# Sparse attention in a two-layer trunk: block choice moved to the end of the compressed stage and into the low-part score product

### Which function is being tuned?

```python
def nsa_mixer(x, w_in, cmp_pe, cmp_w1, cmp_w2, w_out):   # 16 heads in 4 groups, head width 64
    ...
    s_cmp = jnp.einsum('btghd,bngd->bghtn', q, kcmp) * scale      # 63 compressed blocks
    p_cmp = masked_softmax(s_cmp, cmp_mask)     # a row with all masked gives zeros
    o_cmp = jnp.einsum('bghtn,bngd->btghd', p_cmp.astype(vcmp.dtype), vcmp)
    imp = jnp.einsum('bghtn,nj->bgtj', p_cmp, cmp_to_slc_weights(n_cmp, n_slc))
    ...
    score = jnp.where(valid, imp + jnp.where(forced, FORCE_SCORE, 0.0), -FORCE_SCORE)
    _, sel = lax.top_k(score, n_sel)            # 8 of 16 blocks of 64 keys, per token and group
    ...                                         # for each block of 128 queries:
        s_s = jnp.einsum('bqghd,bgqkd->bghqk', qblk, kg) * scale  # chosen blocks only
        p_s = masked_softmax(s_s, smask).astype(vg.dtype)
        o_s = jnp.einsum('bghqk,bgqkd->bqghd', p_s, vg)
        ...                                     # o_w: the same over a window of 512 keys
    o = (gates[..., 0:1] * o_cmp + gates[..., 1:2] * o_slc + gates[..., 2:3] * o_win).astype(x.dtype)
    return o.reshape(B, T, NSA_HEADS * DH) @ w_out
```

### Which lines change?

- `selT` gets 32 rows for each group (16 blocks and 16 rows of zeros). The product with `onehot` is gone. For query tiles 4 to 7 of the selected branch, the second score product takes queries from `qS_choice` and keys from `kS_choice`: 64 rows hold the high query against the low key, 32 of the other 64 hold the choice against ones at the block's keys, and the rest are zeros. The product of low query and low key is not made there.
- ScalarE fills them per group: `choice_k` with six copies, `choice_q` with two, `choice_rows` with four. GpSimd clears the free rows and marks the blocks once, beside heads 6 to 13. The low part of the keys is written over `kT`, in place of `kS_lo`.
- The copies for query tiles 4 to 7 stand from head 16 of a group on, not 24.
- In the projection stage the making of `onehot` and the multiplication with `open_mask` for tile 0 are gone; the largest of tile 0 is held at -1e29 or more in its place. `select` follows the whole loop of VectorE, which also takes over two of ScalarE's four last key copies.

```diff
--- before
+++ after
@@ -38,7 +38,7 @@
-FORCE, NEG = 1.0e4, -1.0e30
+FORCE, NEG, NOTHING_OPEN = 1.0e4, -1.0e30, -1.0e29
...
         first = 4 + 2 * c
         if n == 2:
             act.wait_ge(self.key_w_ready, 4)
-        for g in range(2):
+        for g in range(2 if n < 3 else 1):
             for rows in range(2):
                 last = self.nc.scalar.activation(self.nsa.kT[64 * rows:64 * rows + 64, which, 2 * c + g, :],
                                                  pair(self.chip.banks[64 * g:64 * g + 64, first:first + 2, :]), ACT.Copy)
+        last.then_inc(self.key_kept, 1)
+
+    def keep_last_key(self, dve):
+
+        dve.wait_ge(self.key_done, 4)
+        dve.wait_ge(self.key_w_ready, 4)
+        for rows in range(2):
+            last = self.nc.vector.tensor_copy(self.nsa.kT[64 * rows:64 * rows + 64, 1, 3, :], pair(self.chip.banks[64:P, 6:8, :]))
         last.then_inc(self.key_kept, 1)
...
-            if t == 0:
-
-                pool.wait_ge(expd, s + 1)
-                nc.gpsimd.tensor_tensor(view, view, open_mask[:, :, 0:NCMP].broadcast_to([P, HEADS, NCMP]),
-                                        ALU.mult).then_inc(masked, 1)
...
+            if ORDER[s] == 0:
+                then(nc.vector.tensor_scalar(top[:, b, :], top[:, b, :], NOTHING_OPEN, None, ALU.max))
...
-            if ORDER[s] == 0:
-                dve.wait_ge(masked, 1)
-            else:
-                dve.wait_ge(expd, s + 1)
+            dve.wait_ge(expd, s + 1)
...
-                    last = nc.vector.match_replace(sel[:, x, g, :], best[:, x, g, :], score[:, x, g, :], 1e30)
+                    last = nc.vector.match_replace(sel[:, x, g, 0:NSLC], best[:, x, g, :], score[:, x, g, :], 1e30)
             then(last)
-            nc.vector.tensor_scalar(sel[:], sel[:], 1e29, NEG, ALU.is_lt, ALU.mult).then_inc(chosen, 1)
+            nc.vector.tensor_scalar(sel[:, :, :, 0:NSLC], sel[:, :, :, 0:NSLC], 1e29, NEG, ALU.is_lt, ALU.mult).then_inc(chosen, 1)
...
         for s in range(NT + 2):
             if s < NT:
@@ -2124,8 +2120,8 @@
                 invert(s - 1)
             if 0 <= s - 2 < CHOICES:
                 weigh(s - 2)
-            if s - 2 == CHOICES - 1:
-                select()
+        select()
+        proj.keep_last_key(dve)
...
     qS = chip.at("att_q", 36, [P, HPG, T], F32R)
     kS_hi = chip.at("att_k_hi", 52, [P, 2, T], F32R)
-    kS_lo = chip.at("att_k_lo", 60, [P, 2, T], F32R)
+    k_lo_at = chip.at("att_k_lo", KT_AT, [P, 2, GROUPS, T], F32R)
+    kS_choice = [chip.at(f"att_k_choice{a}", 60 + 4 * a, [P, T], F32R) for a in range(2)]
+    qS_choice = chip.at("att_q_choice", CHOICE_AT, [P, HPG, T - FIRST_SEL * P], F32R)
+    CHOICE = slice(FIRST_SEL * P, T)
...
+            def choice_k(part):
+                columns = slice(PARTS[part][0] * P, PARTS[part][1] * P)
+                act.wait_ge(k_lo, g * len(PARTS) + part + 1)
+                for a in range(2):
+                    half = slice(64 * a, 64 * a + 64)
+                    last = nc.scalar.activation(kS_choice[a][half, columns], k_lo_at[half, SLC, g, columns], ACT.Copy)
+                last.then_inc(k_choice, 1)
+
+            def choice_q(a):
+                rows = slice(64 * a, 64 * a + 64)
+                nc.scalar.activation(qS_choice[rows, a:HPG:2, :], nsa.qT[rows, 2 * g:2 * g + 2, tokens],
+                                     ACT.Copy, scale=SCALE).then_inc(q_choice, 1)
+
+            def choice_rows(a):
+                if g == 0 and a == 0:
+                    act.wait_ge(zeroed, 4)
+                other = 64 - 64 * a
+                chosen = nsa.selT[SEL_ROWS * g:SEL_ROWS * (g + 1), CHOICE]
+                for h in range(a, HPG, 2):
+                    last = nc.scalar.activation(qS_choice[other:other + SEL_ROWS, h, :], chosen, ACT.Copy)
+                last.then_inc(q_choice, 1)
+
             if p == 0 and g:
                 return [(0, lambda: round_q(0)), (1, lambda: round_q(1)), (3, round_k), (5, round_v)]
-            return [(0, lambda: round_q(0)), (1, round_k), (2, lambda: round_q(1)), (3, round_v)]
+            first = [(0, lambda: round_q(0)), (1, round_k), (2, lambda: round_q(1)), (3, round_v)]
+            if p == 1:
+                return first + [(4, lambda: choice_k(0)), (5, lambda: choice_k(1))]
+            if p == 2:
+                return (first + [(4, lambda: choice_k(2))] + [(5 + a, lambda a=a: choice_q(a)) for a in range(2)]
+                        + [(7 + a, lambda a=a: choice_rows(a)) for a in range(2)])
+            return first
 
         for _, step in high_parts(0, 0):
             step()
         for b in range(2):
             act.wait_ge(nsa.p_cmp_stored[b], 16 * (NT // 2))
-        beside_head = {at + x: step for (g, p), at in steps_at(57, (3, 24)).items() for x, step in high_parts(g, p)}
+        beside_head = {at + x: step for (g, p), at in steps_at(57, (3, 16)).items() for x, step in high_parts(g, p)}
...
         def low_k(g, p):
             tokens = slice(PARTS[p][0] * P, PARTS[p][1] * P)
             pool.wait_ge(k_hi, g * len(PARTS) + p + 1)
-            nc.gpsimd.tensor_tensor(kS_lo[:, :, tokens], nsa.kT[:, :, g, tokens], kS_hi[:, :, tokens].bitcast(F32),
+            nc.gpsimd.tensor_tensor(k_lo_at[:, :, g, tokens], nsa.kT[:, :, g, tokens], kS_hi[:, :, tokens].bitcast(F32),
                                     ALU.subtract).then_inc(k_lo, 1)
 
-        beside_head = {at + (3 if p == 0 else 1): (g, p) for (g, p), at in steps_at(57, (3, 24)).items()}
+        def clear_keys(a):
+
+            nc.gpsimd.memset(kS_choice[a][64 - 64 * a:P - 64 * a, :].bitcast(F32), 0.0).then_inc(zeroed, 1)
+
+        def clear_queries(a):
+
+            nc.gpsimd.memset(qS_choice[64 - 64 * a:P - 64 * a, a:HPG:2, :].bitcast(F32), 0.0).then_inc(zeroed, 1)
+
+        def mark_blocks(a):
+
+            pool.wait_ge(zeroed, 4)
+            at = kS_choice[a][64 - 64 * a:64 - 64 * a + SEL_ROWS, :].rearrange("r (j k) -> r j k", k=SLC_LEN)
+            nc.gpsimd.affine_select(out=at, in_=at.bitcast(F32), compare_op=ALU.not_equal, fill=1.0, base=0,
+                                    pattern=[[-1, NSLC], [0, SLC_LEN]], channel_multiplier=1).then_inc(blocks_marked, 1)
+
+        constants = {6: (lambda: clear_queries(0), zeroed, 1), 8: (lambda: clear_queries(1), zeroed, 2),
+                     9: (lambda: clear_keys(0), zeroed, 3), 10: (lambda: clear_keys(1), zeroed, 4),
+                     12: (lambda: mark_blocks(0), blocks_marked, 1), 13: (lambda: mark_blocks(1), blocks_marked, 2)}
+
+        beside_head = {at + (3 if p == 0 else 1): (g, p) for (g, p), at in steps_at(57, (3, 16)).items()}
...
+                if m in constants:
+                    pool.wait_ge(scaled, m + 1)
+                    make, done, count = constants[m]
+                    make()
+                    pool.wait_ge(done, count)
...
-        beside_head = {at + x: step for (g, p), at in steps_at(57, (3, 24)).items() for x, step in low_parts(g, p)}
+        beside_head = {at + x: step for (g, p), at in steps_at(57, (3, 16)).items() for x, step in low_parts(g, p)}
...
             if J in need:
                 pe.wait_ge(q_lo, need[J] * 2 + 2)
                 pe.wait_ge(k_lo, need[J] + 1)
+                if i == FIRST_SEL:
+                    pe.wait_ge(k_choice, 3 * (g + 1))
+                    pe.wait_ge(q_choice, 4 * (g + 1))
+                    pe.wait_ge(blocks_marked, 2)
             q = qS[:, h, i * P:(i + 1) * P]
+            if choice:
+                q_low, k_low = qS_choice[:, h, (i - FIRST_SEL) * P:(i - FIRST_SEL + 1) * P], kS_choice[h % 2]
+            else:
+                q_low, k_low = q, k_lo_at[:, branch, g, :]
             for c, at in enumerate(range(lo, hi, HALF)):
                 end = min(at + HALF, hi)
                 out = banks[:, slot_banks(m)[0] + c, 0:end - at]
                 diagonal = end == hi
                 oldest = branch == WIN and c == 0 and i >= WINDOW // P
                 nc.tensor.matmul(out, q, kS_hi[:, branch, at:end], start=True, stop=False)
-                last = nc.tensor.matmul(out, q, kS_lo[:, branch, at:end], start=False,
-                                        stop=not (diagonal or oldest or choice))
-                if choice and at < i * P:
-                    width = min(end, i * P) - at
-                    last = nc.tensor.matmul(out[:, 0:width], nsa.selT[:, i * P:(i + 1) * P], nsa.onehot[:, g, at:at + width],
-                                            start=False, stop=not diagonal)
+                last = nc.tensor.matmul(out, q_low, k_low[:, at:end], start=False, stop=not (diagonal or oldest))
                 if oldest:
                     last = nc.tensor.matmul(out[:, 0:P], chip.ident_bf[:], chip.too_old[:], start=False, stop=not diagonal)
```

More of the change, by code:

```diff
@@ L1639, in _ @@
         last.then_inc(summed, 1)
-FT_AT, KT_AT, V_AT, SEL_AT, ONEHOT_AT, VC_AT = 68, 116, 148, 164, 166, 174
+FT_AT, KT_AT, V_AT, SEL_AT, CHOICE_AT, VC_AT = 68, 116, 148, 164, 166, 174
+SEL_ROWS = 32
```

(33 more changed lines are left out.)

### What does the profiler show before the change?

How to read it: one execution, slowest core, us unless ns; L and a number is a source line. 1 busy time by engine, 2 the same in 40 slices (tenths; PEclk the granted TensorE clock), 3 DMA queues, 4 the chain that set the end, 5 groups by cost and what they waited for, 6 DMA issues and landing times. The chain is left out here.

```text
span 3012.6 us, 36136 instructions
## 1 busy us (share of the span) xinstructions
PE 2823.7 (94%) x13510; PEld 2265.2 (75%) x13510; DVE 1515.9 (50%) x1876; ACT 1347.2 (45%) x2083; POOL 1282.2 (43%) x776
## 2 busy tenths in 40 slices
PE   7999698989989799999999799999998999999998
PEld 5898466666657688888787587788777788887877
DVE  2005778788766555544555311321465455555544
ACT  3223677677755544444343322311354444443332
POOL 1304534343434566665444222011433766663532
PEclk9999899999999999999999899999999999999999
DMA  3101100000014222222545211433643222223553
GB/s 143 42 29 42 32 6 10 8 10 8 8 66 146 72 93 79 81 83 91 193 138 193 92 62 59 156 122 115 227 158 128 78 84 84 81 80 129 178 179 122
DMA packets 122954, 279.39 MB, mean 93 GB/s; under 512 B 41954, under 2 KB 58658, under 8 KB 115746
## 3 DMA queue, kind: packets, MB, share of 16 engines
q1 hardware_dynamic: 122788, 277.18, 27.3%
HBM read 216.39 MB, written 60.75 MB: 92 GB/s over the span
## 5 line engine op out<-in xcount | busy, mean ns | idle before, releaser
L663 POOL TENSOR_TENSOR ffn_down_w_lo<-ffn_down_raw_w,ffn_down_w_hi 128x1024 fp32r<-128x1024 f32 x88 | 213.4, 2428 | 293.3 <-ACT ffn_down_w_hi L530 293.1
L1189 PE MATMUL banks<-seven,up_z_hi 128*128 128x512 f32 x1056 | 326.7, 390 | 10.7 <-ACT up_h_v L997 8.8
L702 DVE TENSOR_TENSOR ffn_down_p_lo<-ffn_down_raw_p,ffn_down_p_hi 128x512 fp32r<-128x512 f32 x88 | 207.3, 2362 | 194.5 <-ACT ffn_down_p_hi L535 194.3
L1189 PEld LDWEIGHTS banks<-seven,up_z_hi 128*128 128x128 f32 x1056 | 197.3, 188 | 56.1 <-ACT up_h_v L997 13.0
L1189 PE MATMUL banks<-seven,up_x_hi 128*128 128x512 f32 x704 | 222.4, 398 | 13.5 <-DVE seven L737 10.6
L2385 DVE TENSOR_TENSOR att_pT_lo<-banks,att_pT_hi 128x512 fp32r<-128x512 f32 (+1 forms) x296 | 202.2, 689 | 64.1 <-ACT att_pT_hi L2302 50.0
L829 PE MATMUL banks<-ffn_down_w_hi,ffn_down_p_hi 128*128 128x512 f32 x704 | 218.4, 392 | 14.0 <-DVE ffn_down_p_lo L702 10.4
L2302 ACT ACTIVATE att_pT_hi<-banks 128x512 fp32r<-128x512 f32 (+1 forms) x296 | 175.8, 596 | 114.6 <-PE banks L2465 113.1
L829 PE MATMUL banks<-ffn_down_w_hi,ffn_down_p_lo 128*128 128x512 f32 x704 | 217.6, 390 | 0.0
L829 PE MATMUL banks<-ffn_down_w_lo,ffn_down_p_hi 128*128 128x512 f32 x704 | 217.5, 390 | 0.0
L1189 PE MATMUL banks<-seven,up_y_hi 128*128 128x512 f32 x704 | 216.9, 389 | 0.6 <-DVE seven L758 0.6
(11 more groups left out here) (331 smaller groups left out, 6904.4 us busy)
## 6 DMA issues: line engine op xcount, KB each, us to landing
up_raw<-in_ffn_w_up SPq DMA_DIRECT2D x44, 1024.0 KB, 4.9
ffn_down_raw_w<-in_ffn_w_down SPq DMA_DIRECT2D x88, 512.0 KB, 3.6
gated<-up_cg SPq DMA_DIRECT2D x44, 512.0 KB, 2.6
ffn_down_raw_p<-gated SPq DMA_DIRECT2D x88, 256.0 KB, 3.7
sg_down_raw_w<-in_sg_w_out SPq DMA_DIRECT2D x32, 512.0 KB, 3.7
out_raw_w<-in_nsa_w_out SPq DMA_DIRECT2D x16, 512.0 KB, 3.8
ffn_down_x<-x_mid SPq DMA_DIRECT2D x16, 512.0 KB, 4.2
v_raw<-in_sg_w_v SPq DMA_DIRECT2D x16, 512.0 KB, 3.6
```

Source lines behind the costliest of these rows:

```text
L663: self.nc.gpsimd.tensor_tensor(self.w_lo[s][:], self.raw_w[j % 2][:], self.w_hi[s][:].bitcast(F32), ALU.subtract).then_inc(self.w_lo_done, 1)
L702: self.nc.vector.tensor_tensor(lo[:], self.p_raw(j), hi[:].bitcast(F32), ALU.subtract).then_inc(self.p_lo_done, 1)
L1189: last = nc.tensor.matmul(self.bank(n, bank), a[:, k, :], self.seven.factor(product, part, k), start=(first and k == 0 and x == 0), stop=( ...
```

### What were the times without the change?

| | |
|---|---|
| measured, median of 3 | 3020.28 us |
| the profiled execution's own time | 3014.32 us |
| its span in the trace | 3012.6 us |
| PE busy | 2823.7 us, 94% |
| DVE busy | 1515.9 us, 50% |
| ACT busy | 1347.2 us, 45% |
| POOL busy | 1282.2 us, 43% |
| product with `onehot`, count in the trace | 112 (64 of 512 keys, 16 each of 384, 256 and 128) |

### What did the forecast say?

TensorE was taken to bound the attention, busy 130.13 of 140 us. Product -28, copies +10, GpSimd's clearing and marking +2 and compressed stage's end -4 gave -20 us, so 3000 us, range 2984 to 3012.

### What happened to the run time?

Change in run time: -0.34%.

The changed kernel takes 3009.88 us (median of 16 runs, 2999.35 to 3017.2) against 3020.45 us (median of 16, 3017.19 to 3022.72) in the same sets. The ratio is 0.9966, with a 95% interval of 0.9959 to 0.9973, so the change is worth 10.6 us. The runs of the changed kernel lie three times as wide apart as those of the kernel before.

The account below looks back on a forecast made before the run.

Parts of the forecast that it names:

- The product: Attention, TensorE's queue: removing the choice's product takes out 40 us over four groups, of which 28 us remain as gain.
- The copies on ScalarE: Beside narrow heads: twelve copies per group take 7 us, 28 in all; a third, 10 us, is charged.
- GpSimd's constants: GpSimd's clearing and marking for the choice's operands were forecast to add 2 us.
- The end of the compressed stage: Before the first attention product: mask wait goes, GpSimd's last products end earlier, choice and two key copies last; 4 us gained.
- The wait for the mask: End of compressed stage: VectorE's 4.46 us wait on GpSimd's masking was forecast to go, within the 4 us gained.
- The rival: Theory B of the experiments: copies hidden, attention loses time through TensorE's 1.2 GHz level, 81 us against 43; no chance given.
- The warning of 3026 us for a slower kernel: Attention: copies stall TensorE for their full 28 us, only 20 of the 40 us return; chance of slower 0.04.

### Why the prediction had the direction right and the size twice too large

The forecast was 3000 us, 20 us less; the kernel took 3009.88, 10.6 us less. The main cause of the measured outcome is two large terms against each other. Taking the third score product out of TensorE's queue is worth 33.7 us: alone, with the rest as before, the kernel took 2985.56 us. The copies that ScalarE must make for it cost 24.4 us: the changed kernel without them took 2985.47 us. The rest, a gain of about 1 us together, is the clearing and marking by GpSimd, the earlier place of older copies and the end of the compressed stage.

- **The product: the mechanism held, its size was set too low.** It was read as 0.40 us for 512 keys, 40 us in all, of which 28 were to remain because the wide heads come near VectorE's load and the wait for the exponential shows. In the trace its own place in TensorE's queue is worth those 40 us (0.40 us for 512 keys and 0.36, 0.30 and 0.25 for 384, 256 and 128), but the high-key product behind it was slowed as well, 0.34 us to its successor instead of 0.23; with 64 of these some 47 us left the queue. The query tiles that had the product, 4 to 7, fell from 87.0 to 79.3 us per group, and the whole attention by 31.6 us with the product alone gone. TensorE's wait for the exponentials of the selected branch rose from 12.7 to 18.9 us there. So about 0.7 of what was removed came back, the share that was foretold, of a larger sum.
- **The copies on ScalarE: the step that failed.** Their own time was right (7 us per group foretold, 7.3 in the trace). The charge of a third, 10 us, was wrong: they cost 24.4 us, 83% of their 29 us (22.9 us between the two traces). It was taken from ScalarE's free 39 us in a stretch of 140, which is an average over the group. The copies stand beside query tiles 0 to 2, the narrow ones, where TensorE has few transposes and value products queued and the chain of score, largest, exponential, next score into the same banks sets the pace. In tile 2 of the second group of heads ScalarE was busy for 15.08 of 16.30 us, new and moved copies together. Made twice, the copies cost another 31.2 us (3041.07 us). Not all of this is the delay on ScalarE: where TensorE stood equally long at its lower clock level of 1.2 GHz (3.4 us), query tiles 0 to 3 took 54.9 us with the copies and 50.5 without, 4.4 of the 7.3 us. At that rate the last three groups alone come to 13 us (an estimate), more than the 10 us charged for all four. The rest came together with more time at the lower level. The Trainium skill, "TensorE: Matmul & The Clock Gate", section "Architectural detail", says that ScalarE and VectorE are strict FIFO; by that rule a copy in front of an exponential delays it whatever share of the engine is free elsewhere, and the trace agrees: between the exponentials of tile 2 stand copies of 1.04 to 1.26 us.
- **GpSimd's constants: mis-sized.** 2 us were charged; four clearings of 0.95 us and two markings of 1.14 us, each with some 0.23 us of waiting behind it, stand ahead of the gating of heads whose own work is 0.56 us. With the copies out of the way, leaving the constants out shortened the first group of heads by 9.0 us in the trace (132.5 to 123.5 us), with 16 us less at the lower clock level, while the median moved from 2985.47 to 2982.33 us, 3.1 us only. What they cost the whole kernel is not settled between these two figures.
- **The moved copies: a term that was left out.** The copies for tiles 4 to 7 now stand from head 16 on, not 24. Without the twelve new copies, tiles 0 to 3 of the last three groups took 50.5 us where the kernel before with the product alone gone took 51.5 to 53.1. Over four groups that is about 6.6 us gained, worked out from the traces and not run by itself. At equal time on the lower clock level it is 1.0 us in the one group that can be compared; the rest cannot be told from the clock.
- **The end of the compressed stage: 4 us foretold, 0.8 found.** The wait for the mask went as foretold. But the choice, put last, meets GpSimd's last products: its first three steps took 2.22, 2.18 and 1.98 us, where two of them take 0.61 and 0.40 when the choice stands in the loop. With it in the loop the stage is 2.7 us shorter.

In the traces, -31.6 for the product, +22.9 for the copies, +9.0 for the constants, -6.6 for the moved copies and -0.8 for the compressed stage make -7.1 us. These are differences between kernels that follow one another, so they add up by construction. Behind the attention, where nothing was changed, the trace of the changed kernel is 3.4 us longer, as are those of other runs, by 2.5 to 6.9 us. The last 3.5 us to the 10.6 of the medians lie between executions and were not placed.

The rival was that TensorE, with less to do, stood at its lower clock level, and that this was the loss. As the whole cause it fell: with the product alone gone TensorE stood at this level for 29.6 us of the attention, as before (29.5), and the whole gain of 33.7 us was there. As a part it may stand. In the changed kernel it was 68.7 us, and in its 16 executions a lower mean clock goes with a longer time. Two groups with 10 and 17 us more of it took 2.6 and 4.9 us more in query tiles 0 to 3 for the same code, some 7 of the 22.9 us that the copies cost in the traces. With a first score product issued twice in tiles 1 to 3 the lower level fell to 34.6 us and the kernel took 3008.2 us, the same within its interval, but with some 16 us of added work for TensorE (an estimate). No run held the clock up without adding work, so the clock's share stays an estimate.

The warning of 3026 us for a slower kernel priced the copies at their full 28 us but the product at 20. The copies came near that price, and the product did not: it was worth 33.7 us.

### What carries over to other kernels?

Charge new work on an engine at the place where it is put. An engine that is free for 28% of a stage on average can still be the link in the chain that sets the pace of the narrow part, and there a copy costs most of its duration (4.4 of 7.3 us here at an equal clock, and nearly all of it with the clock that goes with it). Work that is needed later belongs beside the stretch that another engine bounds: the wide tiles here held 79.3 us with and without everything else, though no run here put the copies there. Before a step of many small operations is moved behind a loop, look at what the other engines do at that moment.

### What did the runs show of the hardware?

- Small VectorE operations stretch while GpSimd works on SBUF tiles: the same step of 128x256 took 0.40 us and 1.98 us, and another 0.61 and 2.22 us, the long ones beside GpSimd products of 1.9 to 2.3 us. The Trainium skill, "SBUF — State Buffer", section "SBUF: two separate sides", says that the two engines share a port pair as an exclusive lock: a GpSimd operation and a VectorE operation in a two-port mode or with two SBUF inputs hold it for a whole instruction, whichever starts first. The durations agree, since a stretched step lasts about as long as a GpSimd product.
- A product in bf16 between products of 32-bit operands costs more than its columns: the choice's product of 512 keys held TensorE for 0.40 us, while a score product of the same width held it for 0.23, and the 32-bit product behind it took 0.34 us to its successor instead of 0.23. Whether this is the type or the 64 rows of that product was not run apart.
- With copies and clearings added on other engines TensorE's granted clock is lower where it now waits: 0.79 against 1.00 in tile 2 of the second group of heads, and 0.73 against 0.88 over tiles 0 to 3 of the first. The executions of the changed kernel also spread further, 18 us against 5.5, and the spread goes with the mean clock: 2999.35 us at 0.975, 3014.63 to 3017.2 us at 0.968. Taking work from TensorE alone did not do this: without the third product it stood at the lower level for 29.6 us of the attention, against 29.5.
